# Moving the fetch of the second router table and of the linear attention's small table behind the first layer's expert reads

## The edit

The two small transfers leave the place between the expert parts. `late` is issued behind the wait for the last expert read of layer 0, ahead of `wgu`; `router` behind `causal`. `late` signals another semaphore (the one of the mask rows, renamed `rows_or_low`), and job "lr" waits for it there; the second layer's logits wait for two router loads on `in_moe` instead of three transfers.

```diff
-    IN_MOE = [16, 48]
+    IN_MOE = [16, 32]
@@ experts(l, first), on SyncE
             for p in range(done // 2, PARTS):
-                if (l, p) == (0, PARTS // 2):
-                    sp.dma_start(router[:, :], a["late"][:, ROUTER:2 * ROUTER]).then_inc(in_moe, 16)
-                    sp.dma_start(late, a["late"][:, 2 * ROUTER:]).then_inc(in_moe, 16)
                 if split(l, p):
@@ SyncE, behind layer 0's experts
         sp.wait_ge(FAST.read, read_by(0, 39))
         sp.dma_start(SLOT[1], a["gla_parts"][1]).then_inc(w_gv, 16)
         sp.wait_ge(FAST.read, read_by(0, 2 * PARTS - 1))
+        sp.dma_start(late, a["late"][:, 2 * ROUTER:]).then_inc(rows_or_low, 16)
         sp.dma_start(wgu, a["gate_up"]).then_inc(in_tables, 16)
         sp.dma_start(causal, a["const"][:, TW:CW]).then_inc(in_c, 16)
+        sp.dma_start(router[:, :], a["late"][:, ROUTER:2 * ROUTER]).then_inc(in_moe, 16)
         sp.wait_ge(g_job, K_END)
@@ TensorE, latent attention
-            pe.wait_ge(in_rows, 16 * N_ROWS)
+            pe.wait_ge(rows_or_low, 16 * N_ROWS)
@@ TensorE, GLA, job "lr"
-                    pe.wait_ge(in_moe, IN_MOE[1])
+                    pe.wait_ge(rows_or_low, 16 * (N_ROWS + 1))
```

More of the change, by code:

```diff
@@ L284, in build @@
     ps = ctx.enter_context(nc.psum_tensor("ps", [P, 8, 512], F32))
-    names = """in_x0 in_x1 in_meta w_z0 z1_or_chunk in_c in_moe in_tables in_rows w_q w_kv w_out w_gq w_gk w_gv w_gr
+    names = """in_x0 in_x1 in_meta w_z0 z1_or_chunk in_c in_moe in_tables rows_or_low w_q w_kv w_out w_gq w_gk w_gv w_gr
         act_link dve_link pool_link zeroed consts
@@ L298, in build @@
     S = {n: sem(n) for n in names.split()}
-    (in_x0, in_x1, in_meta, w_z0, z1_or_chunk, in_c, in_moe, in_tables, in_rows, w_q, w_kv, w_out, w_gq, w_gk, w_gv, w_gr,
+    (in_x0, in_x1, in_meta, w_z0, z1_or_chunk, in_c, in_moe, in_tables, rows_or_low, w_q, w_kv, w_out, w_gq, w_gk, w_gv, w_gr,
      act_link, dve_link, pool_link, zeroed, consts,
@@ L508, in _ @@
                 sp.dma_start(t[QK + r:QK + r + 1, :, :],
-                             a["mask_rows"][m, r:r + 1].unsqueeze(1).to_broadcast([1, HEADS, POS])).then_inc(in_rows, 16)
+                             a["mask_rows"][m, r:r + 1].unsqueeze(1).to_broadcast([1, HEADS, POS])).then_inc(rows_or_low, 16)
         sp.dma_start(wmo, a["mla_o"].rearrange("p (k n) -> p k n", k=KD)).then_inc(w_out, 16)
```

## What the kernel has to compute

```python
for i in range(DEPTH):                       # 2 layers, h has 1024 columns
    hn = rms_norm(h, norm_mix[i])
    h = h + (mla_mixer(hn, ...) if i % 2 == 0 else gla_mixer(hn, ...))
    h = h + hier_moe(rms_norm(h, norm_ffn[i]), moe_w_rg[i], ..., moe_w_down[i])

def gla_mixer(h, w_in, w_gate_up, b_gate, g_out, w_o):
    z = h @ w_in
    q, k, v, g_lr, r = jnp.split(z, ...)     # g_lr has 16 columns
    log_a = log_sigmoid(g_lr @ w_gate_up + b_gate) / GLA_TAU
    ...

def hier_moe(t, w_rg, b_rg, w_re, b_re, w_gate, w_up, w_down):
    g_logits = t @ w_rg + b_rg               # the router, 4 groups
    e_logits = t @ w_re + b_re               # and 32 experts
    ...                                      # top group, top 2 experts in it, gates
    for e in range(N_EXPERTS):
        out = out + gates[:, e:e + 1] * ((silu(t @ w_gate[e]) * (t @ w_up[e])) @ w_down[e])
```

## Where the time went without the edit

| | before |
|---|---|
| median of three runs | 678.55 us |
| profiled execution, span | 678.5 us |
| TensorE (PE) busy | 630.3 us, 93% |
| VectorE (DVE) busy | 231.4 us, 34% |
| chain that ended last | PE 79%, DMA 15% |
| moved by DMA | 233.89 MB, mean 345 GB/s |

### Its profile

How to read it: one execution, slowest core, us unless ns; L and a number is a source line. 1 busy time by engine, 2 the same in 40 slices (tenths; PEclk the granted TensorE clock), 3 DMA queues, 4 the chain that set the end, 5 groups by cost and what they waited for, 6 DMA issues and landing times.

```text
span 678.5 us, 9528 instructions
## 1 busy us (share of the span) xinstructions
PE 630.3 (93%) x4125; PEld 342.0 (50%) x4125; DVE 231.4 (34%) x486; ACT 128.5 (19%) x284; POOL 50.9 (8%) x73
## 2 busy tenths in 40 slices
PE   7999999999999997999899999999999998688677
PEld 6744876455445445345368645654644442323323
DVE  2136864145221120121055996431721121201102
ACT  2145763111010000100023323221221000000001
POOL 1134100000000000000030710010000000000000
PEclk8999999999999996999999999999999999979789
DMA  9910492949999999999992416979899999999996
GB/s 354 380 46 1 190 426 84 422 183 379 427 431 431 437 431 424 429 427 424 427 437 93 185 63 258 394 309 433 345 411 443 426 428 428 426 430 433 432 418 245
DMA packets 12831, 233.89 MB, mean 345 GB/s; under 512 B 1648, under 2 KB 3184, under 8 KB 3952
## 3 DMA queue, kind: packets, MB, share of 16 engines
q1 hardware_dynamic: 12368, 233.02, 81.8%
q10 hardware_dynamic: 416, 0.18, 0.1%
HBM read 232.15 MB, written 1.05 MB: 344 GB/s over the span
## 4 chain that ended last, share of the span: by engine, by line
PE 79%; DMA 15%; another core or an unknown queue 2%; ACT 1%; issue 1%; DVE 1%; SPq 0%; DVEq 0%
PE ps L1069 14%; PE ps L725 8%; PE ps L819 8%; PE ps L1293 7%; DMA mem<-in_experts 7%; DMA rows<-in_experts 7%; PE ps L1084 6%; PE ps L1110 6%; PE ps L906 4%; PE ps L1281 4%; PE ps L856 3%; PE ps L811 2%; PE ps L846 1%; DMA mem<-in_mla_w_in 1%
## 5 line engine op out<-in xcount | busy, mean ns | idle before, releaser
L1069 PE MATMUL ps<-mem,hT 128*32 128x512 f32 x896 | 107.9, 625 | 16.7 <-DMA mem<-in_experts 16.5
L2038 DVE TENSOR_TENSOR mem<-mem,ps 128x256 f32<-128x256 f32 x16 | 9.7, 608 | 181.1 <-ACT mem L1552 181.1
L1069 PEld LDWEIGHTS ps<-mem,hT 128*32 128x32 f32 x896 | 28.4, 114 | 81.0 <-issue 58.9
L819 PE MATMUL ps<-mem,rows 128*128 128x128 f32 x480 | 63.2, 290 | 5.3 <-issue 4.9
L819 PEld LDWEIGHTS ps<-mem,rows 128*128 128x128 f32 x480 | 58.6, 201 | 13.0 <-issue 10.7
L725 PE MATMUL ps<-mem,hT 128*128 128x512 f32 x128 | 57.5, 598 | 0.0
L1110 PE MATMUL ps<-hT,mem 128*128 128x512 f32 x120 | 55.7, 606 | 0.3
L1084 PE MATMUL ps<-mem 128*32 128x512 f32 x368 | 42.0, 595 | 5.8 <-ACT mem L1556 5.1
L2033 DVE TENSOR_TENSOR hT<-ps,gn 128x512 f32<-128x512 f32 x32 | 22.1, 691 | 51.7 <-PE ps L811 34.7
L1110 PEld LDWEIGHTS ps<-hT,mem 128*128 128x128 f32 x120 | 21.5, 189 | 33.4 <-issue 33.4
L725 PEld LDWEIGHTS ps<-mem,hT 128*128 128x128 f32 x128 | 23.5, 190 | 26.9 <-issue 26.8
(11 more groups left out here) (362 smaller groups left out, 761.2 us busy)
## 6 DMA issues: line engine op xcount, KB each, us to landing
mem<-in_experts SPq DMA_DIRECT2D x33, 4096.0 KB, 29.4
mem<-in_experts SPq DMA_DIRECT2D x12, 2048.0 KB, 29.3
rows<-in_experts SPq DMA_DIRECT2D x6, 4096.0 KB, 31.2
mem<-in_gla_parts SPq DMA_DIRECT2D x3, 4096.0 KB, 13.4
rows<-in_experts SPq DMA_DIRECT2D x4, 2048.0 KB, 34.3
mem<-in_mla_o SPq DMA_DIRECT2D x1, 4096.0 KB, 29.8
mem<-in_experts SPq DMA_DIRECT2D x4, 1024.0 KB, 6.0
mem<-in_gla_parts SPq DMA_DIRECT2D x2, 2048.0 KB, 44.3
```

The costliest lines, as they stand in the source:

```text
L819: mm = pe.matmul(spot(k), rows[:, k * P:(k + 1) * P], Sg[:, i, :], start=first and k % HK == 0, stop=not first, skip_group_check=True)
L1069: mm = pe.matmul(ps[32 * j:32 * j + 32, 2, :], xe[:, k, 32 * j:32 * j + 32], w[:, c, j, :], start=k == 0, stop=k == KD - 1)
```

## Measured

The edit cost 1.9% of the run time.

| | before | after |
|---|---|---|
| median of five runs of each | 678.84 us (678.27 to 679.39) | 692.37 us (691.06 to 693.16) |
| ratio, 95% interval | | 1.019 (1.0178 to 1.0203) |
| profiled execution, span | 678.5 us | 691.4 us |
| TensorE waits for `late` | none | 10.9 us, once |

A forecast was written before the change was run, and what follows sets the result against it. Layer 0's experts were taken as transfer-bound, the GLA as paced by nearly gapless TensorE. 678.5 - 0.7 (gain) + 10.5 (wait) + 4 (clock) = 692.3 us; predicted 692.0 us, range 687.0 to 695.5.

The forecast's parts named there:

- The landing time, read off a neighbour: GLA job "lr": `late` queues behind 4 MB like wgu (18.1 us), lands about 361.8 us; TensorE stands 10.5 us from 351.3 us.
- That the wait is passed on to the end: Rest of the GLA: TensorE nearly gapless, its progress starts layer 1's expert stream, so the 10.5 us reach the end.
- The clock, the term that was mis-sized: TensorE behind the wait in the GLA: its clock falls as after an earlier 4.18 us idle stretch, charged 4 us.
- The gain: Layer 0's expert stream: 0.30 MB fewer at 429 GB/s, so the last experts and all behind come about 0.7 us earlier.
- The sum: Whole kernel: 678.5 - 0.7 + 10.5 + 4 = 692.3 us; 688.3 us if the clock holds.
- called free in its new place: Second router table: not needed until about 469 us, so its new place costs nothing.
- The one way to the other side: `late` in the GLA: lands within 7 us, not held behind 4 MB, giving 677.9 us; within 0.2% 0.03, faster 0.04.

## Afterwards

### Why the prediction was right

The main cause of the measured 13.5 us (678.84 to 692.37 us) is one wait: TensorE's low-rank gate job in the gated linear attention (GLA) stood for 10.9 us until the GLA's small table landed, because that table had been issued behind 4 MB of value weights. With this table alone put back between the expert parts, the kernel took 678.74 us, ratio 0.9994; with the router table alone put back and the wait kept, 691.21 us, ratio 1.0181; with the table issued late as in the change but ahead of the 4 MB, 679.38 us, ratio 1.0004. These ratios are to 679.17 us, the median of the kernel before in the same comparison.

**The landing time, read off a neighbour.** The prediction took it from another small transfer that was already issued at that place and needed 18.1 us, and expected a wait of 10.5 us from 351.3 us on. The table landed 17.9 us behind its issue and the wait was 10.9 us. The reason given, the 4 MB ahead in the queue, was shown by turning the order round: 8.1 us to landing, 1.2 us of wait. The table landed 0.3 us behind the 4 MB in the changed kernel. The Trainium skill, page "DMA: Bandwidth & Descriptors", section "Two DMAs through the same engine are not ordered", says that within one queue of one DMA engine descriptors start in order; the trace agrees, with 131 KB and 256 KB landing after 17.9 and 18.1 us behind the 4 MB. Whether another queue would have brought the table earlier was not tried.

**That the wait is passed on to the end.** It was argued from TensorE's gapless GLA and from the fact that its progress starts layer 1's expert stream. The shift is 12.44 us at the GLA's value product (381.97 to 394.41 us), 12.44 us at the output product (448.67 to 461.11), 12.44 us where layer 1's experts become bound by their transfers (555.07 to 567.51), and 12.9 us at the end. Nothing in between absorbed it. For a saving of only 1.9 us, the clock's part with the idle time filled, the runs do not show that it reaches the end: 691.63 us with 10.5 us of unread multiplications in the wait, 692.22 us without, and the intervals overlap.

**The clock, the term that was mis-sized.** The prediction charged 4 us, from a stretch of 20 us at a mean clock of 0.74 behind an idle 4.18 us. It measured about 2.4 us, and 2.0 us in two further traces with the same wait: from the start of the low-rank gate job to the value product TensorE took 33.05 us instead of 30.69, with that job at 2.04 us instead of 0.95. The step that failed was to carry over the cost of the earlier fall nearly whole. There the clock still read 1.00 in the 10 us that held the idle time, and 0.51 in the 10 us of work behind it; here it was 0.78 in 350 to 360 us, when TensorE did almost nothing and a low clock cost nothing, then 0.50 for 5 us and 0.91 for 5 us more. The kernel before, by stretch (columns TensorE, its weight loads, VectorE, ScalarE, GpSimd, granted clock, DMA share, GB/s):

```profile
250.00:260.00 10.00, 6.49 (x48) 1.94 (x46) 0.60 (x1) 1.00 (x2) 0.00 (x0) 1.00 0.99 423
260.00:270.00 10.00, 9.33 (x43) 8.66 (x44) 0.69 (x1) 0.00 (x0) 0.00 (x0) 0.51 0.98 421
```

There the low level lay on work for nearly the whole of the second row. Only what falls on work is paid for.

Nor was the earlier fall a steady price. The same jobs of layer 0 behind the same idle stretch, first in the kernel before (three lines), then in the kernel with the small table alone put back (three lines):

```profile
261.90 3.71 PE ps L819 x16
265.61 1.15 PE ps L811 x4
266.76 3.71 PE ps L819 x16
...
260.51 3.37 PE ps L819 x16
263.87 0.64 PE ps L811 x4
264.51 1.98 PE ps L819 x16
```

Some 25 us later in the kernel before, at full clock, the same two kinds of job took 1.98 and 0.64 us. Over the five jobs from the end of the idle time the fall cost 4.6 us in the trace that the prediction read and 1.7 us in the other one, behind idle stretches of 4.18 and 4.78 us; the changed kernel, traced twice, lost 4.3 and 2.4 us there. So one trace gave one draw out of a wide spread, near its upper end.

That the idle time in the GLA is the cause of the low clock behind it was shown by filling it: with 10.5 us of unread multiplications ahead of the wait the job took 1.12 us, the next product 1.99 us instead of 2.96, and the clock stayed at 1.00. The Trainium skill, page "TensorE: Matmul & The Clock Gate", section "What's actually happening", says that the slow state is the default and that activity releases it; by that rule the filled wait keeps the clock, and the trace agrees.

**The gain.** Taking 0.30 MB out of the expert stream was worth 0.7 us in the prediction. In the two traces TensorE reached the gate job 0.8 us earlier (350.50 against 351.28 us). But the last expert transfer ended anywhere from 339.5 to 342.2 us in kernels that differ little up to there, and at 341.4 and 340.3 us in two traces of the changed kernel itself, so 0.8 us in one pair of traces is not shown to be the change.

**The sum.** In the traces, up to the value product: -0.78 + 10.86 + 2.36 = 12.44 us, against -0.7 + 10.5 + 4 = 13.8 us forecast. A wait 0.4 us longer and a clock loss 1.6 us smaller offset each other in part; with 0.5 us more within layer 1's experts the pair of traces came to +12.9 us. The medians differ by 13.5 us; the 0.6 us between the two are within the scatter of single executions, which is over 1 us for either kernel. That the forecast of 692.0 us lies so near to 692.37 us is partly luck of the terms. The router table was called free in its new place, and the run with it put back shows no difference that can be resolved.

The one way to the other side, that a small transfer would slip past the 4 MB and land within 7 us, did not happen.

### What to carry to other kernels

When a small transfer is moved, find another one that is already issued at the new place and read its time from issue to landing: it includes all that is queued ahead, and here it gave the wait within 0.4 us. Compare that with the moment at which the first user asks, not with the size of the transfer. If a table must be fetched late, issue it ahead of the large transfer that is needed later, as the run with the order turned round did: its wait was 1.2 us instead of 10.9; and taking 0.30 MB off a transfer-bound stream of 100 MB could at best give 0.7 us, so there was little to win for the risk.

### What the hardware showed beyond that

Each unread 128x128 float32 multiplication left two records of 0.113 us in the trace, so 86 of them took 19.4 us; the estimate of 10.2 us, from other rows with one record of about 0.12 us each, was half of that. And an idle stretch does not cost a fixed sum by its clock: behind 4.18 us of idle time the clock was 0.51 over 10 us of work, behind 10.9 us it was 0.50 over 5 us and 0.91 over the next 5, because part of the low stretch lay inside the idle time. The same idle stretch in layer 0 cost the jobs behind it 4.6 us in one trace (4.18 us idle) and 1.7 us in another (4.78 us idle), so a price read from a single trace needs a second one beside it. Why the clock comes back when it does was not tried.
